# The last branch's gate products moved beside the DeltaNet's state chain, and its four head norms formed together

## What was changed

The state chain and the norms become generators of their own. The eight gate products of branch 2 join the filler, which runs beside the state chain at two steps for each of its steps; their sigmoids go to eight tiles of their own. The four norms: all four heads are squared into separate tiles, four products with 32 columns of the averaging matrix write the sums to 32 rows each of one bank, one square root and one reciprocal serve them all, and a product with a broadcast identity column spreads each head's row over a bank, which VectorE multiplies from there. After the meeting only the branch products remain. The corresponding edits of ScalarE's and GpSimd's programs for the rounding of weights are left out below.

```diff
         fill = self.pe_merge(e, U, um, [(0, 40), (1, 28)])
         pump(self.pe_gdn(e), fill, 1.0)
+        fill = itertools.chain(fill, self.pe_last_gates(e, U, um))
+        pump(self.pe_gdn_states(e), fill, 2.0)
         drain(fill)
+        self.pe_gdn_norms(e)
         self.pe_meet(e, "met3")
-        drain(self.pe_merge(e, U, um, [(2, 52)]))
+        for f in range(KD):
+            drain(self.pe_product(e, "lin", ("mb", 2, f), "w_branch_gdn_2", f, lambda k: t(52 + k),
+                                  lambda k: self.branch_ready(2), range(4)))
...
+    def pe_last_gates(self, e, U, um):
+        for f in range(KD):
+            yield from self.pe_product(e, "lin", ("mg", 2, f), "w_in_2", 60 + f, U, um)
+            yield
...
+    def pe_gdn_norms(self, e):
+        PE, AC, VE, SQ = self.PE, self.AC, self.VE, self.gdn_norm_squares()
+        bank = self.pe_take(e, "mat", "gdn_sums")
+        for h in range(HEADS):
+            e.wait_ge(*AC.at("gdn_square", h))
+            last = e.matmul(bank[32 * h:32 * h + 32, :], self.c("mean_head")[:, 0:32], SQ[h], start=True, stop=True)
+        last.then_inc(PE.sem, PE.mark("gdn_sums"))
         for h in range(HEADS):
             bank = self.pe_take(e, "mat", "gdn_norm", h)
-            e.wait_ge(*AC.at("gdn_square", h))
-            e.matmul(bank, self.c("mean_head"), S[h % 2], start=True, stop=True).then_inc(PE.sem, PE.mark("gdn_norm", h))
-            yield
+            e.wait_ge(*VE.at("gdn_inverse"))
+            e.matmul(bank, self.c("ident")[:, 32 * h:32 * h + 1].to_broadcast([P, P]), self.S[2], start=True,
+                     stop=True).then_inc(PE.sem, PE.mark("gdn_norm", h))
...
+    def act_gdn_norms(self, e):
+        PE, AC, SQ = self.PE, self.AC, self.gdn_norm_squares()
         for h in range(HEADS):
-            self.act_head_norm(e, "gdn", h, t(36 + h), S[h % 2], S[2],
-                               *([VE.at("gdn_y", h - 1)] if h else [VE.at("gdn_new", NCH - 1)]))
-            yield
+            AC.after(e).activation(SQ[h], self.t(36 + h), ACT.Square).then_inc(AC.sem, AC.mark("gdn_square", h))
+        e.wait_ge(*PE.at("gdn_sums"))
+        self.act_std(e, self.S[2], ("gdn_sums",), 1e-6)
...
+    def dve_gdn_norms(self, e):
+        t, PE, AC, VE = self.t, self.PE, self.AC, self.VE
+        self.dve_inverse(e, self.S[2], ("gdn_sums",))
+        VE.here("gdn_inverse")
         for h in range(HEADS):
-            if h == 0:
-                e.wait_ge(*PE.at("gdn_o", BLK - 1))
-            self.dve_head_norm(e, "gdn", h, t(36 + h), Dt(12 + h), t(52 + h), "gdn_norm_g_2", S[2])
-            yield
+            O = t(36 + h)
+            e.wait_ge(*PE.at("gdn_norm", h))
+            VE.after(e).scalar_tensor_tensor(O, O, self.v("gdn_norm_g_2"), self.bank("gdn_norm", h), ALU.mult,
+                                             ALU.mult).then_inc(VE.sem, VE.mark(frees=("gdn_norm", h)))
+            VE.after(e).tensor_tensor(t(52 + h), O, t(self.GD[12 + h]), ALU.mult).then_inc(VE.sem, VE.mark("gdn_y", h))
...
+        for f in range(KD):
+            Y, gate = t(self.Y[f]), t(self.GATE[f])
+            e.wait_ge(*AC.at("mg", 2, f))
+            e.wait_ge(*PE.at("mb", 2, f))
+            VE.after(e).tensor_tensor(gate, gate, self.bank("mb", 2, f), ALU.mult).then_inc(
+                VE.sem, VE.mark(frees=("mb", 2, f)))
+            VE.after(e).tensor_tensor(Y, Y, gate, ALU.add).then_inc(VE.sem, VE.mark("y2", f))
```

More of the change, by code:

```diff
@@ L275, in __init__ @@
         self.Y = [32, 33, 34, 35, 56, 69, 57, 58]
+        self.GATE = [24, 25, 26, 27, 67, 68, 70, 71]
         self.gcols = m.small[:, 224:288].rearrange("p (q b h) -> p q b h", q=4, h=HEADS)
@@ L825, in pe_gdn, with pe_gdn_states @@
             yield from in_step(head(h, *sets[0]), head(h + 1, *sets[1]))
+    def pe_gdn_states(self, e):
+        t, PE, AC, VE = self.t, self.PE, self.AC, self.VE
+        Dt = lambda k: t(self.GD[k])
+        WT, ATN, KDT = (lambda h, o=o: t(o + h) for o in (44, 48, 63))
+        UV = t(59, 4)
         st = lambda c: t(52 + c % 4)
@@ L853, in pe_gdn, with gdn_norm_squares @@
                 last.then_inc(PE.sem, PE.mark("gdn_o", p))
+    def gdn_norm_squares(self):
+        return [self.S[0], self.S[1], self.S[4], self.t(72)]
+    def pe_gdn_norms(self, e):
[5 more added lines that the diff above has]
+        last.then_inc(PE.sem, PE.mark("gdn_sums"))
         for h in range(HEADS):
             bank = self.pe_take(e, "mat", "gdn_norm", h)
-            e.wait_ge(*AC.at("gdn_square", h))
-            e.matmul(bank, self.c("mean_head"), S[h % 2], start=True, stop=True).then_inc(PE.sem, PE.mark("gdn_norm", h))
-            yield
+            e.wait_ge(*VE.at("gdn_inverse"))
+            e.matmul(bank, self.c("ident")[:, 32 * h:32 * h + 1].to_broadcast([P, P]), self.S[2], start=True,
+                     stop=True).then_inc(PE.sem, PE.mark("gdn_norm", h))
     def pe_block3(self, e):
@@ L1299, in act_block2 @@
         pump(self.act_gdn(e), fill, 1.0)
+        fill = itertools.chain(fill, self.act_last_gates(e))
+        pump(self.act_gdn_states(e), fill, 2.0)
         drain(fill)
+        self.act_gdn_norms(e)
+        self.act_highs(e, "mb", 2, 0)
         self.act_meet(e, "met3")
[L1302 to L1308, removed]
+        for f in range(KD):
+            self.act_highs(e, "mb", 2, f)
+            e.wait_ge(*VE.at("y2", f))
+            AC.after(e).activation(r(44 + f), t(self.Y[f]), ACT.Copy).then_inc(AC.sem, AC.mark("y2_high", f))
         for f in range(KD):
@@ L1388, in act_merge, with act_last_gates @@
                 yield
+    def act_last_gates(self, e):
+        for f in range(KD):
+            self.act_highs(e, "mg", 2, f)
+            yield
+            self.act_copy_out(e, ("mg", 2, f), self.t(self.GATE[f]), ACT.Sigmoid)
+            yield
     def act_head_norm(self, e, st, h, O, sq, std, *ready):
@@ L1487, in act_gdn @@
         WT, UV = (lambda h: t(44 + h)), t(59, 4)
-        O4 = t(36, 4)
         def head(h, KB, GAM, AMAT, AM, TI, TT, PM):
@@ L1507, in act_gdn, with act_gdn_states @@
             yield from in_step(head(h, *sets[0]), head(h + 1, *sets[1]))
+    def act_gdn_states(self, e):
+        PE, AC, O4 = self.PE, self.AC, self.t(36, 4)
         for c in range(NCH):
@@ L2047, in dve_block2 @@
         pump(self.dve_gdn(e), fill, 1.0)
+        fill = itertools.chain(fill, iter(range(2 * KD)))
+        pump(self.dve_gdn_states(e), fill, 2.0)
         drain(fill)
+        self.dve_gdn_norms(e)
         self.dve_meet(e, "met3")
[L2050 to L2054, removed]
+        for f in range(KD):
+            Y, gate = t(self.Y[f]), t(self.GATE[f])
[4 more added lines that the diff above has]
+            VE.after(e).tensor_tensor(Y, Y, gate, ALU.add).then_inc(VE.sem, VE.mark("y2", f))
+            for f in ([f - 1] if 0 < f < KD - 1 else [f - 1, f] if f else []):
                 self.dve_low(e, self.Y[f], 44 + f, t(self.Y[f]), AC.at("y2_high", f), "y2_low", f)
@@ L2122, in dve_merge @@
                 VE.after(e).tensor_tensor(tmp if br else Y, tmp, self.bank("mb", br, f), ALU.mult).then_inc(
-                    VE.sem, VE.mark("merge", br, f, frees=("mb", br, f)))
+                    VE.sem, VE.mark(*(() if br else ("merge", br, f)), frees=("mb", br, f)))
                 if br:
-                    VE.after(e).tensor_tensor(Y, Y, tmp, ALU.add).then_inc(
-                        VE.sem, VE.mark(*(("y2", f) if br == 2 else ())))
+                    VE.after(e).tensor_tensor(Y, Y, tmp, ALU.add).then_inc(VE.sem, VE.mark("merge", br, f))
                 yield
@@ L2262, in dve_gdn @@
         ATN, KDT = (lambda h, o=o: t(o + h) for o in (48, 63))
-        UV = t(59, 4)
         elast = small[:, 24:56].rearrange("p (h c) -> p h c", h=HEADS)
@@ L2318, in dve_gdn, with dve_gdn_states @@
             yield from in_step(head(h, *sets[0]), head(h + 1, *sets[1]))
+    def dve_gdn_states(self, e):
+        t, small, PE, AC, VE = self.t, self.small, self.PE, self.AC, self.VE
+        UV = t(59, 4)
+        elast = small[:, 24:56].rearrange("p (h c) -> p h c", h=HEADS)
         st = lambda c: t(52 + c % 4)
@@ L2602, in pool_merge, with pool_last_gates @@
                 yield
+    def pool_last_gates(self, e):
+        for f in range(KD):
+            self.lows(e, self.GP, "mg", 2, f)
+            yield
+            yield
     def pool_block2(self, e):
@@ L2625, in pool_block2 @@
         pump(self.pool_gdn(e), fill, 1.0)
+        fill = itertools.chain(fill, self.pool_last_gates(e))
+        pump(iter(range(2 * NCH - 2)), fill, 2.0)
         drain(fill)
+        self.lows(e, self.GP, "mb", 2, 0)
         self.pool_meet(e, "met3")
-        drain(self.pool_merge(e, [2]))
+        for f in range(KD):
+            self.lows(e, self.GP, "mb", 2, f)
     def pool_gla(self, e):
@@ L2680, in pool_gdn @@
             yield from in_step(head(h), head(h + 1))
-        yield from iter(range(2 * NCH - 2 + HEADS))
     def gpsimd_program(self, e):
```

## The program it belongs to

```python
def gated_head_rmsnorm(o, gate, g, n_heads):          # 4 heads of 128
    oh = o.reshape(b, s, n_heads, w // n_heads).astype(F32)
    oh = oh * lax.rsqrt(jnp.mean(oh * oh, axis=-1, keepdims=True) + RMS_EPS) * g.astype(F32)
    return oh.reshape(b, s, w) * jax.nn.silu(gate.astype(F32))

def step(state, inp):                                  # gated_deltanet, 8 chunks of 64 tokens
    q_, k_, u_, w_, g_, a_ = inp
    v_new = u_ - jnp.einsum('bhik,bhkv->bhiv', w_, state)
    o = (jnp.einsum('bhik,bhkv->bhiv', q_ * jnp.exp(g_)[..., None], state)
         + jnp.einsum('bhij,bhjv->bhiv', a_, v_new))
    g_last = g_[..., -1]
    state = (state * jnp.exp(g_last)[..., None, None]
             + jnp.einsum('bhjk,bhjv->bhkv', k_ * jnp.exp(g_last[..., None] - g_)[..., None], v_new))
    return state, o
...
o_gdn = gated_deltanet(...)                            # ends in gated_head_rmsnorm(o, z, norm_g, 4)
gates = jax.nn.sigmoid(merge.astype(F32)).reshape(b, s, N_BRANCHES, D_MODEL)   # merge: columns of h @ w_in
y = (gates[:, :, 0] * (o_gla @ w_branch_gla) + gates[:, :, 1] * (o_att @ w_branch_att)
     + gates[:, :, 2] * (o_gdn @ w_branch_gdn))
x = x + y @ w_out
```

## Where the time went without the edit

| quantity | before |
|---|---|
| device time, median of 3 | 4159.26 us |
| the profiled execution: its own time, its span | 4160.61 us, 4158.8 us |
| busy over the span: PE, PE weight load, DVE, ACT, POOL | 88%, 68%, 51%, 35%, 7% |
| 2189 to 2240 us, most of the state chain: PE busy, granted TensorE clock | 51.00 of 51.00 us, 1.00 |
| 2240 to 2257 us, its end | 13.80 of 17.00 us, 0.87 |
| 2257 to 2291 us, the head norms | 8.30 of 34.00 us, 0.50 |
| 2291 to 2370 us, the merge of branch 2 | 74.53 of 79.00 us, 0.95 |

### Profiler output for the unedited kernel

The page is one execution under the profiler, slowest core; times in us unless marked ns, Lnnn a source line. Parts: engine busy times, 40 slices in busy tenths (PEclk is TensorE's granted clock), DMA queues, the critical chain, the costliest instruction groups (busy, mean ns, idle before and its releaser), DMA issues.

```text
span 4158.8 us, 40064 instructions
## 1 busy us (share of the span) xinstructions
PE 3667.8 (88%) x15604; PEld 2830.2 (68%) x15604; DVE 2130.0 (51%) x2801; ACT 1468.0 (35%) x1824; POOL 291.0 (7%) x152
## 2 busy tenths in 40 slices
PE   7999778898999866778997999998998888798998
PEld 5887665576887555545775678874786666686886
DVE  7556699644333356454333243334537776534443
ACT  2322226423222553345221232233425445323222
POOL 3000000000000233111220100000000000000000
PEclk9999899899999977778998999999999999898999
DMA  7553112122322110111111222321221111122222
GB/s 289 187 183 111 61 65 77 64 85 72 99 99 92 51 41 31 38 35 40 44 46 38 77 81 96 97 91 57 69 89 52 50 51 51 51 95 68 98 99 72
DMA packets 94110, 331.52 MB, mean 80 GB/s; under 512 B 10448, under 2 KB 11600, under 8 KB 93664
## 3 DMA queue, kind: packets, MB, share of 16 engines
q1 hardware_dynamic: 92336, 325.68, 23.7%
q10 hardware_dynamic: 1584, 3.28, 0.2%
HBM read 326.82 MB, written 2.10 MB: 79 GB/s over the span
## 4 chain that ended last, share of the span: by engine, by line
PE 65%; DVE 23%; ACT 9%; issue 2%; DMA 0%; DVEq 0%; POOL 0%; SPq 0%; ACTq 0%; POOLq 0%
PE bank L371 16%; PE bank L372 16%; PE bank L373 16%; DVE work L1893 7%; PE bank L416 3%; DVE scratch L1797 2%; DVE weight_ring_low L1699 2%; PE bank L440 2%; PE bank L441 2%; PE bank L442 2%; PE bank L375 2%; PE bank L786 2%; DVE work L2478 1%; ACT weight_ring_high L1048 1%; ACT L1645 1%
## 5 line engine op out<-in xcount | busy, mean ns | idle before, releaser
L371 PE MATMUL bank<-work_split,weight_ring_high 128*128 128x512 f32 x3664 | 1510.9, 412 | 113.8 <-DVE weight_ring_low L1699 93.1
L372 PE MATMUL bank<-work_split,weight_ring_high 128*128 128x512 f32 x3664 | 1457.7, 398 | 0.0
L373 PE MATMUL bank<-work_split,weight_ring_low 128*128 128x512 f32 x3664 | 1454.4, 397 | 0.0
L371 PEld LDWEIGHTS bank<-work_split,weight_ring_high 128*128 128x128 f32 x3664 | 708.3, 193 | 331.2 <-issue 99.1
L1699 DVE TENSOR_TENSOR weight_ring_low<-weight_ring,weight_ring_high 128x1024 fp32r<-128x1024 f32 (+1 forms) x452 | 547.6, 1211 | 558.6 <-ACT weight_ring_high L1048 545.5
L372 PEld LDWEIGHTS bank<-work_split,weight_ring_high 128*128 128x128 f32 x3664 | 708.5, 193 | 154.5 <-issue 15.4
L373 PEld LDWEIGHTS bank<-work_split,weight_ring_low 128*128 128x128 f32 x3664 | 706.1, 193 | 152.8
L1048 ACT ACTIVATE weight_ring_high<-weight_ring 128x1024 fp32r<-128x1024 f32 (+1 forms) x528 | 554.7, 1051 | 686.0 <-PE bank L373 475.0
L1699 POOL TENSOR_TENSOR weight_ring_low<-weight_ring,weight_ring_high 128x1024 fp32r<-128x1024 f32 x76 | 187.5, 2467 | 1018.5 <-ACT weight_ring_high L1048 622.4
L440 PE MATMUL bank<-work_split,weight_ring_high 128*128 128x512 f32 x448 | 181.4, 405 | 64.4 <-DVE work_split L1786 44.9
L1893 DVE SCALAR_TENSOR_TENSOR work<-work,vector_columns 128x511 f32<-128x511 f32 (+14 forms) x240 | 176.7, 736 | 8.5
(11 more groups left out here) (335 smaller groups left out, 3319.1 us busy)
## 6 DMA issues: line engine op xcount, KB each, us to landing
weight_ring<-weights SPq DMA_DIRECT2D x504, 512.0 KB, 3.3
work<-ada_w_T SPq DMA_DIRECT2D x72, 512.0 KB, 4.4
weight_ring<-weights SPq DMA_DIRECT2D x24, 384.0 KB, 3.0
weight_ring<-weights SPq DMA_DIRECT2D x24, 256.0 KB, 2.6
work<-x SPq DMA_DIRECT2D x4, 512.0 KB, 11.5
work<-rel_rows ACTq DMA_DIRECT2D x8, 256.0 KB, 2.8
out<-work SPq DMA_DIRECT2D x1, 2048.0 KB, 6.2
constant_columns<-constants SPq DMA_DIRECT2D x1, 1408.0 KB, 7.6
```

The source lines that it names most:

```text
L371: e.matmul(bank, pair(w[0], at), x, start=first, stop=False)
L372: e.matmul(bank, pair(w[0], at), x_low, start=False, stop=False)
L373: last = e.matmul(bank, pair(w[1], at), x, start=False, stop=end)
```

## Forecast, written ahead of the run

TensorE was taken to bound the stages on both sides of the head norms, the norms being a chain passing between engines. 5 us from the state chain's end plus 15 from the norms made 20, so 4139.5 us, range 4132 to 4147.

## Measured

The edit saved 0.6% of the run time.

The kernel takes 4135.46 us, the median of 4 runs (4133.89 to 4136.18), against 4159.35 before (4 runs): a ratio of 0.994 with a 95% interval of 0.9925 to 0.9956. The gain is 23.9 us, the forecast was 20 (4139.5 us, range 4132 to 4147). The profiled execution took 4136.18 us and spans 4134.4. From here on "the chain" is the chain of the eight chunk states.

A forecast was written before the change was run, and what follows sets the result against it.

The forecast's parts named there:

- Moving the gates is an exchange: Merge to state chain: 43.6 us of PE gate products change place; only the chain's end, some 5 us, is gained.
- The norms take 19.5 us: Between the last state-output copy and the merge: four heads normed together need about 19.5 us, not 34.5, saving 15.
- If the sums fall to the half clock it takes 4144 us: In the head norms: the four sums, priced at a full clock, run at half clock; kernel about 4144 us.
- If the clock rises during the spreading products the merge begins warm and it takes 4136 us: From norms into merge: the clock rises during spreading products, so branch products start warm; kernel about 4136 us.
- The strongest way to a slower kernel: Consecutive gate products each wait about 3.5 us for ScalarE's rounding and GpSimd's subtraction, eight times: 4167 us; slower: chance 0.03.

## Afterwards

### Why the forecast held, and where the rest of the gain came from

The main cause is the head norm. Forming the four norms together cut the stretch from the last copy of the state outputs to the merge's first product from 34.46 to 17.37 us, so 17.1 of the 23.9 us. With the norms together and the gate products left in the merge that stretch was 17.81 us and the kernel 15.4 us faster than before; with the gate products moved and the norms one by one the stretch stayed at 33.68 us and the kernel was 8.1 us faster. The forecast of 4139.5 us added up 5 us from moving the gates and 15 from the norms; in the profiles it was 5.5 and 17.1, and 1.4 more in a stage that the forecast left out.

Two things change at once in the norms: one reciprocal stands for four, and no head waits for the end of the one before. No run parts them. An estimate from the trace's durations of the reciprocal (3.35 us) and of the two operations behind it (0.75 and 0.69): four rounds that only overlapped would still keep VectorE busy for 4 x 4.79 = 19.2 us, more than the 17.4 us of the whole new norm.

- **Moving the gates is an exchange: right.** The forecast was that 43.6 us of gate products leave the merge and enter the state chain, and that only the chain's uncovered end, about 5 us, is gained. With the gates moved alone the merge shrank by 43.66 us and the chain grew by 39.00, so it gained 4.7. PE was already busy beside the chain, so there was nothing else to hide them under. Much of this gain does not need the move: with the norms together, the gates left where they were and the old filler spread over the chain's whole length, the chain took 64.71 us where it took 67.64 before, and the whole kernel 4136.61 us, 1.2 us from the change.
- **The norms take 19.5 us: the mechanism was right, two terms were too large.** They took 17.4. Four spreading products were priced at 2.1 us each, the time of a lone product at the half clock; in a row they follow each other by 1.71 us, since the end of each lies under the next, and VectorE's last pair of operations started 7.1 us after the first product and not 8.4. The sums were priced at 4.0 us, one behind the other; 3.3 us passed from the first one's start to the root, and what the root waited for last was its own table load.
- **If the sums fall to the half clock it takes 4144 us: wrong mechanism.** With the norms together alone the chain's end was left uncovered and the sums did run at a granted clock of 0.50, yet the norms took only 0.4 us more than in the change, where the forecast had about 4.5. That this kernel took 4143.69 us, near that 4144, is chance. Sums that go to four different 32 rows of a bank run beside each other; with all four sent to the same 32 rows their passes ran one behind the other, 0.85 us apart at the half clock.
- **If the clock rises during the spreading products the merge begins warm and it takes 4136 us: the clock rose, but the merge did not stay warm.** The granted clock was full by 2311.3 us and PE then waited 1.91 us for the last head. The merge's first 0.9 us still had the full clock, the next 3.4 us the half. In the first 6 us of the merge it was 0.52 before and 0.57 with the gates moved alone, and against the latter the merge was 0.8 us shorter (33.89 and 34.70), not the 3.5 of the forecast. That the time is near 4136 us is therefore luck: it comes from the norms' terms and the stage behind the merge. With the norms together alone the first 6 us of the merge did have the full clock, behind a wait of 3.00 us, and its merge took 75.85 us where 78.36 passed before. So the length of the wait does not tell which of the two comes. The merge's start in the kernel before, after the change (two lines), and with the norms together alone (stretch, length, busy time of each engine, granted clock, DMA's share and GB/s):

```profile
2291.17:2297.17 6.00, 6.00 (x15) 4.71 (x16) 0.00 (x0) 2.27 (x2) 2.36 (x1) 0.52 0.00 0
...
2313.20:2314.10 0.90, 0.90 (x2) 0.49 (x3) 0.00 (x0) 0.00 (x0) 0.00 (x0) 1.00 0.00 0
2314.10:2317.50 3.40, 3.40 (x5) 1.35 (x4) 0.00 (x0) 0.00 (x0) 0.00 (x0) 0.50 0.00 0
...
2273.39:2279.39 6.00, 6.00 (x25) 4.80 (x26) 0.00 (x0) 2.53 (x3) 2.39 (x1) 1.00 0.00 0
```

- **The stage behind the merge, which the sum left out, gave 1.4 us, for two reasons.** The products with `w_out_2` and the norm behind them took 62.51 us and 63.92 before. That norm needs the same root, and since no sigmoid runs between the head norms and it any more, the root's table is still loaded: the load of 1.28 us is gone, and PE's wait at the stage's end fell from 9.53 to 8.80 us. The other 0.7 us fits the clock: in the stage's first 6 us the granted clock was 0.62, with 17 passes of PE, where it was 0.50 with 14 before, and a pass there lasts 0.23 us at the full clock. Both kernels with the gates moved show 62.5 us; both with the gates in the merge keep the wait of 9.53 us and show 63.3 to 63.4. The table load before, and the stage's first 6 us before and after:

```profile
2423.99 1.28 ACT L1077 ACT_TABLE_LOAD   x1
...
2369.53:2375.53 6.00, 6.00 (x14) 4.75 (x15) 2.34 (x2) 0.00 (x0) 0.00 (x0) 0.50 0.00 0
...
2347.09:2353.09 6.00, 6.00 (x17) 4.78 (x18) 2.33 (x2) 0.00 (x0) 0.00 (x0) 0.62 0.00 0
```

- **The strongest way to a slower kernel did not come.** Gate products in a row were to wait for the rounding of their weights, about 3.5 us each. PE was busy for 106.59 of the 106.60 us of the state chain: GpSimd's subtractions took 25.08 us of that stretch and kept ahead.

One thing stays open. The two halves of the change, each alone, gained 15.4 and 8.1 us, whose sum is near the 23.9 of both; but in the stretches around the change they gained 19.8 and 6.8 against 24.0 together. Of the 2.6 us that are missing together, 1.7 lie in the merge: the halves gained 2.51 and 43.66 us there, both together 44.47, since the full clock at its start, worth 2.5 us with the norms together alone, did not last after the change. Why it did not is open. The kernel with the norms together alone gave 5.6 us back in later, unchanged stages, where the granted clock came back later; that the sums of whole times agree may be chance.

### What to carry to other kernels

Before work is moved beside a chain as filler, look whether PE is idle there: where it is busy the move is an exchange, and only the stretch without filler is gained, which a slower pace of the old filler may cover as well. Short rounds that pass between three engines (ScalarE, TensorE, VectorE) are worth joining: a reciprocal over 128 rows took the same time as over 32 (3.35 and 3.34 us), so one serves four heads, and a product spreads the rows again. The order of activation functions reaches beyond the place that is edited: a root that follows a root needed no table load here, which saved 0.7 us.

### What the runs showed of the hardware

Products with 32 columns that go to different 32 rows of a bank run beside each other even when each begins when its input comes: 0.66 us apart at the half clock, where one in the same rows needs about 1.71 us (two passes, 0.85 us apart). The Trainium skill states the concurrency in "TensorE: Matmul & The Clock Gate", section "Part 3: Packing small matmuls — row/col tiling": small products at different positions in the array run concurrently, the column position being given by where in PSUM the output starts. This case's traces agree in that, by the two spacings above.

A reciprocal of 512 columns took 3.34 us on 32 rows and 3.35 us on 128.
